# Sixteen steps' normed tiles: transposed by the DMA crossbar instead of TensorE

## The diff under test

The normed tiles lie in pairs (`xs_pair`, two buffers of two tiles; the three halo tiles get buffers of their own and are still transposed by TensorE, in `hx`). SyncE issues one transposing transfer for each pair, SBUF to SBUF, into `hR` (two buffers of 128 x 16 x 128 fp16); VectorE reads that and writes `hT`, in four operations of 256 columns a quarter. TensorE's `xt` is gone from the steps (`xt` remains in the FFN), the quarter order has `xd` in its place, and a tile's `square` waits for the transfer that frees its buffer. The semaphore of the `EB` load is merged into another.

```diff
 def order_a():
-    L = [("xt", 0, i) for i in range(4)]
+    L = [("xd", 0, i) for i in range(4)]
     for i in range(4):
-        L += [("v", 0, i), ("xt", 1, i)]
+        L += [("v", 0, i), ("xd", 1, i)]
     L += [("hx", i) for i in range(4)] + [("k", 0, i) for i in range(4)]
     for S in range(1, 12):
         for i in range(4):
-            L += [("xt", S + 1, i), ("v", S, i)] + lagged(S, i) + [("k", S, i)]
+            L += [("xd", S + 1, i), ("v", S, i)] + lagged(S, i) + [("k", S, i)]
...
     xs_mark = M.top
-    xs_ring = M.ring("xs", 8, [128, D], F16)
+    xs_pair = M.ring("xs", 2, [128, 2, D], F16)
+    xs_ring = [xs_pair[i // 2][:, i % 2, :] for i in range(4)]
+    hR_ring = M.ring("hR", 2, [128, 16, 128], F16)
...
+    xsh_ring = [M.nc.alloc_sbuf_tensor_at("xsh%d" % i, [128, D], F16, offset=over_mark + 4096 + 2048 * i).ap() for i in range(3)]
...
-    def xs_user(g):
-
-        o = g - 8
-        return ("xt", 4 * (o // 4) + 4) if o < 8 else ("hx", 4) if o < 11 else ("xt", 4 * ((o - 3) // 4) + 4)
+    def tile_of(g):
+
+        return g if g < 8 else g - 3
+
+    def xs_of(g):
+        return xsh_ring[g - 8] if 8 <= g < 11 else xs_ring[tile_of(g) % 4]
 
...
-            def xt(key):
-                S, i = key[1:]
-                if S == 16:
-                    return ft(key)
-                b = open_(ev, key).bitcast(F16).rearrange("p (a b) -> p a b", a=2)
-                if i == 0:
-                    pe.wait_ge(s_xs, tile_no(S, 3) + 1)
-                    if S == 0:
-                        pe.wait_ge(s_ini, 8)
-                for a in range(2):
-                    for t in range(4):
-                        kc = 2 * i + a
-                        ins = pe.transpose(out=b[:, a, t * 128:(t + 1) * 128],
-                                           in_=xs_ring[tile_no(S, t) % 8][:, kc * 128:(kc + 1) * 128], identity=ident_h)
-                ins.then_inc(s_mm["xt"], 1)
 
             def v(key):
                 S, i = key[1:]
                 b = open_(ev, key)
                 hT = hT_of(S)
-                if i == 0:
-                    pe.wait_ge(s_rd["xt"], 4 * S + 4)
-                    if S == 0:
-                        pe.wait_ge(s_w["v"], 16)
+                if i % 2 == 0:
+                    pe.wait_ge(s_hT, 4 * S + 2 + i)
+                if i == 0 and S == 0:
+                    pe.wait_ge(s_w["v"], 16)
...
             def square(g):
                 act.wait_ge(s_x[x_slot[g]], 16 * x_nth[g])
-                if g >= 8:
-                    kind, n = xs_user(g)
-                    act.wait_ge(s_mm[kind], n)
-                act.activation(out=xs_ring[g % 8], in_=x_ring[x_slot[g]], func=AF.Square,
+                if g >= 4 and not 8 <= g < 11:
+                    P = tile_of(g) // 2 - 2
+                    act.wait_ge(s_tr[P % 2], 16 * (P // 2 + 1))
+                act.activation(out=xs_of(g), in_=x_ring[x_slot[g]], func=AF.Square,
                                accum_out=st_ring[g % 8][:, 0:1]).then_inc(s_sq, 1)
 
...
-            def xt(key):
+            def xd(key):
                 S, i = key[1:]
-                if S == 16:
-                    return ft(key)
-                b = singles[ev.slot[key]].bitcast(F16).rearrange("p (a b) -> p a b", a=2)
-                dve.wait_ge(s_mm["xt"], ev.n[key])
-                for a in range(2):
-                    kc = 2 * i + a
-                    ins = dve.tensor_scalar(out=hT_of(S)[:, kc, 1:513], in0=b[:, a, :], scalar1=modc[:, 8 + kc:9 + kc],
-                                            scalar2=modc[:, kc:kc + 1], op0=ALU.mult, op1=ALU.add)
-                ins.then_inc(s_rd["xt"], 1)
+                P = 2 * S + i // 2
+                if i % 2 == 0:
+                    dve.wait_ge(s_tr[P % 2], 16 * (P // 2 + 1))
+                if i == 0 and S >= 14:
+                    dve.wait_ge(s_mm["q"], 4 * (S - 13))
+                elif i == 0 and S >= 2:
+                    dve.wait_ge(s_mm["k"], 4 * (S - 1))
+                raw = hR_ring[P % 2].rearrange("p (t k) c -> p t k c", t=2)
+                for kc in range(4 * (i % 2), 4 * (i % 2) + 4):
+                    c = 1 + 256 * (i // 2)
+                    ins = dve.tensor_scalar(out=hT_of(S)[:, kc, c:c + 256].rearrange("p (t c) -> p t c", t=2), in0=raw[:, :, kc, :],
+                                            scalar1=modc[:, 8 + kc:9 + kc], scalar2=modc[:, kc:kc + 1], op0=ALU.mult, op1=ALU.add)
+                ins.then_inc(s_hT, 1)
...
+            def turn(P):
+                sp.wait_ge(s_xs, 2 * P + 2 if P < 4 else 2 * P + 5)
+                if P >= 2:
+                    sp.wait_ge(s_hT, 2 * P - 2)
+                sp.dma_start_transpose(out=hR_ring[P % 2], in_=xs_pair[P % 2].rearrange("p t d -> p (t d)")).then_inc(s_tr[P % 2], 16)
+
+            for g in range(4, 6):
                 load_x(g)
+            turn(0)
+            for g in range(6, 8):
+                load_x(g)
+            turn(1)
+            for g in range(8, 10):
+                load_x(g)
+            turn(2)
+            load_x(10)
+            turn(3)
             for c in range(16, 19):
                 load_wm(c)
...
-            def xt(key):
+            def xd(key):
                 S, i = key[1:]
+                if 1 <= S < 15 and i % 2:
+                    turn(2 * S + 2 + i // 2)
                 if S >= 1 and i < 3 and 19 + 3 * (S - 1) + i < 48:
                     load_wm(19 + 3 * (S - 1) + i)
 
```

More of the change, by code:

```diff
@@ L21 @@
 WV = 552
-NO_PSUM = ("cf", "dg", "wo", "endA", "hs", "sq", "rs", "fs", "fx")
+NO_PSUM = ("xd", "cf", "dg", "wo", "endA", "hs", "sq", "rs", "fs", "fx")
 ROWS = (1, 2, 0) + tuple(range(3, NT))
@@ L142, in order_a @@
             if S < 15:
-                L.append(("xt", S + 1, i))
+                L.append(("xd", S + 1, i))
             for j, h in enumerate(heavy):
@@ L440, in build_program @@
     ev = Events(order_a(), SINGLE)
-    A_KINDS = ["hx", "xt", "v", "k", "q", "kt", "kv", "gt", "gc", "kvh", "kava", "qa", "o", "go", "sp", "sc", "po", "aT", "kvf"]
+    A_KINDS = ["hx", "v", "k", "q", "kt", "kv", "gt", "gc", "kvh", "kava", "qa", "o", "go", "sp", "sc", "po", "aT", "kvf"]
     B_KINDS = ["bq", "E", "S", "kvb", "Rf", "Rb", "hT", "op"]
@@ L470, in sem @@
             return stack.enter_context(nc.semaphore(name))
-        s_mm = {k: sem("mm_" + k) for k in A_KINDS + B_KINDS}
-        s_rd = {k: sem("read_" + k) for k in A_KINDS + B_KINDS}
+        s_mm = {k: sem("mm_" + k) for k in A_KINDS + B_KINDS + ["xt"]}
+        s_rd = {k: sem("read_" + k) for k in A_KINDS + B_KINDS + ["xt"]}
         s_const = sem("consts_loaded")
         s_ini = sem("consts_set")
-        s_eb = sem("eb_loaded")
+        s_hT = sem("hT_modulated")
         s_w = {k: sem("weights_" + k) for k in ("k", "v", "own")}
@@ L529, in build_program @@
         s_grp = [sem("group_loaded%d" % i) for i in range(2)]
+        s_tr = s_grp
+        TR = 256
         s_cfl = [sem("cf_loaded%d" % i) for i in range(3)]
@@ L572, in hx @@
                     pe.wait_ge(s_xs, 11)
+                    pe.wait_ge(s_ini, 8)
                 for a in range(2):
@@ L575, in hx @@
                         kc = 2 * i + a
-                        ins = pe.transpose(out=b[:, a, t * 128:(t + 1) * 128], in_=xs_ring[t][:, kc * 128:(kc + 1) * 128],
+                        ins = pe.transpose(out=b[:, a, t * 128:(t + 1) * 128], in_=xsh_ring[t][:, kc * 128:(kc + 1) * 128],
                                            identity=ident_h)
                 ins.then_inc(s_mm["hx"], 1)
-            def xt(key):
-                S, i = key[1:]
-                if S == 16:
-                    return ft(key)
-                b = open_(ev, key).bitcast(F16).rearrange("p (a b) -> p a b", a=2)
-                if i == 0:
-                    pe.wait_ge(s_xs, tile_no(S, 3) + 1)
-                    if S == 0:
-                        pe.wait_ge(s_ini, 8)
-                for a in range(2):
-                    for t in range(4):
-                        kc = 2 * i + a
-                        ins = pe.transpose(out=b[:, a, t * 128:(t + 1) * 128],
-                                           in_=xs_ring[tile_no(S, t) % 8][:, kc * 128:(kc + 1) * 128], identity=ident_h)
-                ins.then_inc(s_mm["xt"], 1)
             def v(key):
@@ L682, in kava @@
                 hT = hT_of(12 + u)
-                pe.wait_ge(s_rd["xt"], 4 * (12 + u) + 4)
+                pe.wait_ge(s_hT, 4 * (12 + u) + 4)
                 for kc in range(8):
@@ L740, in sc @@
                 pe.wait_ge(s_rd["kvh"], 1)
-                pe.wait_ge(s_eb, 16)
+                pe.wait_ge(s_cB, 16)
                 cs = slice((n % 4) * 128, (n % 4) * 128 + 128)
@@ L791, in endA @@
                 for kind in A_KINDS:
-                    pe.wait_ge(s_mm[kind], 64 if kind == "xt" else ev.total[kind])
+                    pe.wait_ge(s_mm[kind], ev.total[kind])
                 pe.sem_inc(s_endA, 1)
@@ L807, in E @@
                     pe.wait_ge(s_rd["sp"], 4)
```

(42 more changed lines are left out.)

## The computation

```
mod = silu(c) @ w_mod + b_mod
shift1, scale1, ... = split(mod, 6)
hmix = rms_norm(x, g_norm1) * (1.0 + scale1) + shift1
proj = hmix @ w_in
q_a, k_a, v_a, q_m, k_m, v_m, o_m, gates = split(proj, IN_SPLITS)
qk = silu(centred_dwconv(concat(q_m, k_m), conv_w, conv_b))
```

## Where the time went without the edit

| | before |
|---|---|
| time, median of 3 runs | 1333.87 us (1327.04 to 1335.98) |
| profiled execution: span of the slowest core | 1325.0 us |
| spans of the eight cores in it | 1308.3 to 1325.0 us |
| busy PE / DVE / ACT / POOL | 1105.7 / 637.2 / 575.6 / 430.0 us |

### Its profile

One profiled execution on the slowest core, in us unless ns is written; L12 is line 12 of the kernel. 1 busy time (PEld: TensorE's weight loads), 2 busy tenths in 40 slices (PEclk: granted clock), 3 DMA queues, 4 the chain that ended last, 5 costly groups with the idle time before them and its releaser, 6 DMA issues.

```text
span 1325.0 us, 26739 instructions; the slowest of 8 cores (1308.3 to 1325.0 us)
## 1 busy us (share of the span) xinstructions
PE 1105.7 (83%) x9319; PEld 816.1 (62%) x9376; DVE 637.2 (48%) x1241; ACT 575.6 (43%) x1147; POOL 430.0 (32%) x434
## 2 busy tenths in 40 slices
PE   0349888898988798897648778799999999999996
PEld 0238767787655455454445555577686868778683
DVE  3348767887563445445656757432222323223231
ACT  2367656676555464555445655322121312212120
POOL 1616756876532200100124445022231212223102
PEclk9979989999999899898879999999999999999999
DMA  9875885441599766623587876401010100101000
GB/s 295 222 235 176 207 218 181 153 169 64 123 145 151 113 143 114 138 62 108 153 277 246 279 258 197 204 4 64 1 65 1 64 33 33 65 1 64 1 33 32
DMA packets 47266, 168.78 MB, mean 127 GB/s; under 512 B 5280, under 2 KB 13088, under 8 KB 44192
## 3 DMA queue, kind: packets, MB, share of 16 engines
q1 hardware_dynamic: 40656, 126.81, 28.7%
q0 software_dynamic: 4752, 24.53, 13.1%
q10 hardware_dynamic: 1728, 15.73, 3.6%
HBM read 162.06 MB, written 46.82 MB: 158 GB/s over the span
## 4 chain that ended last, share of the span: by engine, by line
PE 61%; DMA 11%; issue 9%; DVE 8%; ACT 6%; POOL 3%; SPq 1%; ACTq 0%; DVEq 0%; POOLq 0%
PE psum L929 23%; PE psum L951 11%; PE psum L626 6%; DMA x<-xp 4%; PE psum L879 3%; PE psum L606 2%; PE psum L714 2%; DVE cv L1377 2%; PE psum L701 2%; PE psum L609 2%; DMA m_t<-m 2%; DMA qT_s<-qT_own 2%; POOL xs L1786 2%; PE psum L745 1%; ACT cv L1054 1%
## 5 line engine op out<-in xcount | busy, mean ns | idle before, releaser
L929 PE MATMUL psum<-hfT,Wfi 128*128 128x256 bf16 x2816 | 311.2, 273 | 3.1 <-DVE hfT L1690 3.1
L929 PEld LDWEIGHTS psum<-hfT,Wfi 128*128 128x128 bf16 x2816 | 274.9, 98 | 36.8 <-issue 3.8
L1726 DVE TENSOR_TENSOR gu<-psum,sg 128x256 bf16<-128x256 f32 x176 | 73.9, 423 | 208.1 <-ACT sg L1289 206.2
L1289 ACT ACTIVATE sg<-psum 128x256 f32<-128x256 f32 x176 | 66.4, 382 | 238.5 <-PE psum L929 238.1
L1786 POOL TENSOR_SCALAR xs<-x,st 128x1024 f16<-128x1024 f32 x55 | 161.7, 2941 | 9.7 <-POOL st L1780 9.7
L951 PE MATMUL psum<-Wfo,gu 128*128 128x512 bf16 x688 | 151.1, 379 | 0.8
L626 PE MATMUL psum<-hT,Wk 128*128 128x258 bf16 x1024 | 129.9, 282 | 9.2 <-DVE cv L1380 6.8
L951 PEld LDWEIGHTS psum<-Wfo,gu 128*128 128x128 bf16 x704 | 68.9, 98 | 81.3
L626 PEld LDWEIGHTS psum<-hT,Wk 128*128 128x128 bf16 x1024 | 100.8, 101 | 25.5 <-issue 10.0
L592 PE MATMUL psum<-ident_h,xs 128*128 128x128 f16 x512 | 42.5, 231 | 75.3 <-POOL xs L1786 53.1
L1937 POOL TENSOR_TENSOR xb<-tt,xb 128x1024 f32<-128x1024 f32 x12 | 28.2, 2348 | 226.5 <-DVE tt L1749 226.5
(11 more groups left out here) (245 smaller groups left out, 1843.2 us busy)
## 6 DMA issues: line engine op xcount, KB each, us to landing
x<-xp SPq DMA_DIRECT2D x67, 512.0 KB, 5.4
wm<-w_mod SPq DMA_DIRECT2D x32, 512.0 KB, 4.9
wfi_s<-w_fi POOLq DMA_DIRECT2D x16, 704.0 KB, 17.9
Wfi<-wfi_s ACTq DMA_DIRECT2D x8, 1408.0 KB, 9.5
xb<-xp SPq DMA_DIRECT2D x16, 512.0 KB, 5.0
out<-oo SPq DMA_DIRECT2D x16, 512.0 KB, 2.9
x_s<-xb SPq DMA_DIRECT2D x13, 512.0 KB, 5.7
Wfo<-wfo_s SPq DMA_DIRECT2D x2, 2816.0 KB, 14.9
```

Source lines behind the costliest of these rows:

```text
L929: ins = pe.matmul(banks[m % 4][:, half * 256:(half + 1) * 256], lhsT=Wfi[kc][:, c0:c0 + 128], rhs=hfT_ring[gi % 2][:, kc, :], start=(kc == ...
L1726: dve.tensor_tensor(out=gu[f], in0=banks[m % 4][:, 256:512], in1=sg_ring[m % 3], op=ALU.mult).then_inc(s_gu, 1)
```

## Timing with the edit

Change in run time: +2.5%.

The kernel with the crossbar transposes takes 1369.06 us (median of 4 runs) against 1331.94 us before; the ratio is 1.0254, with a 95% interval of 1.0204 to 1.0304. One of the four runs, 1400.64 us, was a slow one, with the cores of one die at a lower granted clock, and the ratio leaves it out: by the ratio the change costs some 34 us.

A forecast was written before the change was run, and what follows sets the result against it. TensorE was taken to bound the steady stretch's quarters, 5.39 us each, with VectorE close behind. The terms 20 + 4 - 8 gave 16 us gained, hence 1,318 us, between 1,288 and 1,360.

The forecast's parts named there:

- Transfers of 5 to 8 us, four of them in the way at 2 us each, 8 us lost in all: Steps 1 to 3, where x loads end the waits: new transfers share the engines with x; four at about 2 us, 8 us lost.
- The strongest way to the other side: Normed ring cut to two pairs: 15 us transfers would stretch eleven steps by 3.8 us each, near 1,360 us; slower by over 1%: 0.24.
- A gain of 20 us in steps 4 to 11: Projection steps 4 to 11: removing TensorE's transposes, 0.61 us a quarter, over 32 quarters gives 20 us.
- The modulation costs VectorE the same as before, 1.08 us a quarter, or less: VectorE's modulation, four 256-element ops from SBUF for two of 512 from PSUM: 1.08 us a quarter as before, less if SBUF reads faster.
- Steps 12 to 15, 4 us gained: Steps 12 to 15, longer and waiting for other things: their 12 remaining transposed quarters put at half, 4 us gained.

## Looking back

### Why the prediction was wrong

It forecast 1,318 us, 1.2% faster; the kernel took 1369.06 us against 1331.94, ratio 1.0254 (1.0204 to 1.0304).

**The main cause.** A transfer that transposes a pair of tiles landed in 3.7 us where nothing ran beside it, and took up to 57.8 us beside GpSimd's copies of the FFN weights in step 12. On the four cores that lost time SyncE's queue stood in its issue for 36.4 to 38.2 us, the x loads behind it came late too (8 to 24 us more in the chain of waits), and these cores lost 20 to 38 us between steps 12 and 13. With the 8 copies of that step left out the changed kernel took 1332.42 us, level with the kernel before (1.0001, interval 0.9971 to 1.0032); the kernel before gained nothing from the same edit (1.0026). With the copies of step 12 moved into steps 13 and 14, the stall moved to steps 14 and 15, and the kernel took 1391.94 us; on its slowest core a plain store beside the copies was part of that stall.

**Why these transfers suffer where a load of the same size does not.** The packets under 512 B rose from 5,280 to 71,840 a core: 66,560 more, which is 2,080 for each of the 32 transfers; 2,048 of them carry the 512 KB, 256 B each. An x load moves the same 512 KB in 128 packets of 4 KB. In the 38 us of the stall the copies' queue moved 4.34 MB in 856 packets of about 5 KB, and SyncE's queue 0.26 MB in 1,018 packets: about one for one, so bytes go with packet size. In the kernel before SyncE's queue moved 2.05 MB in the same stretch, in 550 packets beside the copies' 708, and the copies held the engines for 81%: about one for one again, with larger packets. The Trainium skill states in "DMA: Bandwidth & Descriptors", section "Queues, rings and completion order", that an engine serves its queues in turn, packet by packet; these counts agree with it. Seen from this side, a transpose beside a queue of large packets gets the share of its small ones. That is read from two traces: no run changed the size of the packets.

Point by point:

- *Transfers of 5 to 8 us, four of them in the way at 2 us each, 8 us lost in all.* This is the step that failed. The usual length was right (median to landing 6.2 us on the slowest core), and the loss in steps 0 to 5 was 6 us, close to it. But the estimate was put to steps 1 to 3 alone, where x loads stood in the chain, and not to step 12, though the DMA engines were full from 360 to 440 us before the change as well (share 1.01 and 1.00, the last column but one). The strongest way to the other side was seen in the right thing, a transfer longer than the ring of two pairs can bear, and in the wrong place: eleven steps by 3.8 us each, where it was one step by 38 us on the slowest core (89.1 us against a mean of 51.0 before). It was given the lesser chance.

```profile
360.00:400.00 40.00, 36.10 (x280) 24.41 (x282) 22.11 (x35) 22.78 (x36) 14.44 (x16) 0.96 1.01 147
400.00:440.00 40.00, 33.14 (x276) 21.32 (x278) 15.72 (x36) 18.31 (x28) 7.48 (x11) 0.87 1.00 142
```

- *A gain of 20 us in steps 4 to 11, from the 0.61 us that TensorE's transposes took in each quarter of a step.* In steps 5 to 12 the gain was 6.0 us in 28 quarters, 0.21 us each. TensorE's work did go; VectorE took over. It was busy 33.70 of 40 us before and 38.24 after. With half of the modulating operations left out (and the copies moved as above) a quarter took 4.83 us instead of 5.08, against 5.30 before the change. So much of the missing gain lay behind VectorE; with half the modulation the waits for transfers come next.
- *The modulation costs VectorE the same as before, 1.08 us a quarter, or less.* It costs more. In steps 5 to 12, mean of the eight cores, it held VectorE for 1.02 us a quarter before and 1.64 after: 0.62 us more, as much as TensorE was relieved of. The operations are longer beside GpSimd's norm. Across the slowest core one of 256 elements took 342 ns where no norm ran and 577 ns where one did; the one from PSUM in the kernel before took 539 ns for 512 elements with or without a norm. VectorE and GpSimd in one step of the kernel after (start, length): four operations take 1.11 us alone, and 1.88 us beside a norm, ending 0.08 us after it. No run took the norm away, so that it is the cause is read from the trace alone.

```profile
266.64 1.11 DVE L1342 TENSOR_SCALAR hT<-hR,modc 128x256 bf16<-128x256 f16 x4
...
272.05 1.88 DVE L1342 TENSOR_SCALAR hT<-hR,modc 128x256 bf16<-128x256 f16 x4
```

```profile
271.00 2.85 POOL L1781 TENSOR_SCALAR xs<-x,st 128x1024 f16<-128x1024 f32 x1 [0.17 <-POOL st L1775]
```

  The Trainium skill ("SBUF — State Buffer", section "Who interferes with whom") tells of a port pair that VectorE and GpSimd share: an operation of VectorE in a two-port mode and one of GpSimd wait for each other's whole instruction, while one with a single SBUF input outside these modes does not contend. The ends of the held operations agree with such a wait; three of the four beside the norm ran inside it at their usual length, which does not. No run shows in which mode they ran.
- *The start was not in the forecast's sum.* It lost 9.3 us. SyncE's queue of the kernel after, in the first 72 us: the first two transfers are issued among the weight and x loads and hold the queue for 10 and 12 us, where before the change TensorE transposed them as they were normed.

```profile
41.17 10.27 SPq L1970 DMA_TRANSPOSE hR<-xs  x1
51.55 1.77 SPq L1953 DMA_DIRECT2D x<-xp  x2
53.41 11.64 SPq L1970 DMA_TRANSPOSE hR<-xs  x1
```

  No run isolated this term. It is read from the trace alone.
- *Steps 12 to 15, 4 us gained.* Steps 13 to 15 gained 4.5 us, as no stall lay in them. The number fits; no run shows that it came of TensorE's transposes.

So without the stall the sum is 9.3 + 6.2 lost, and 6.0 + 1.4 (steps 12 to 13 on the cores without a stall) + 4.5 + 3.0 (behind step 15) gained: next to nothing, which is what the changed kernel showed without the copies of step 12. The 3.0 us are not to be counted on, as behind step 15 that run took 2.5 us more than the kernel before.

What stays open: which cores stall. In the profiled execution it was one of each pair 0-1, 2-3, 4-5 and 6-7, and in two further executions (1356.62 and 1374.31 us) one core of each pair was late too, not always the same. On the late cores the first copy of step 12 took 10.1 to 11.4 us to land, on the others 6.4 to 8.1 us, and there the first transfer of the step landed in 12 to 15 us. No run tells what decides it. Nor do packet counts explain all of the wait for the x loads: from 408 to 420 us on the slowest core only 26 packets of copied weights started, and 29 packets of x took 5.3 us each. And no run gave the loads a queue of their own, so what the transfer's own lateness costs and what its hold on the queue costs are not told apart.

### What to carry to other kernels

Before work is moved to DMA, look at each stage for what else holds the engines there, and count packets, not only bytes: beside copies in 5 KB packets, 512 KB in 2,080 small packets took up to 57.8 us to land, and 512 KB of x in 4 KB packets about 16. A long issue also holds what the same queue has to issue behind it, here two x loads, until the 38.2 us were over. When the busiest engine is relieved by 0.6 us a quarter, the gain can end at the next engine, and that engine's operations have to be priced with their new form and neighbours: here VectorE's rose by as much.

### What the runs showed of the hardware that was not expected

A transposing transfer of 512 KB from SBUF to SBUF appears as 2,080 packets, nearly all of 256 B, and holds SyncE's queue for 1.6 us at its best, 3.7 us to landing; an x load holds it for 0.3 us. Beside the copies a transposing transfer held the queue for up to 38.2 us. Over the 38 us of the stall about as many packets of SyncE's queue went as of the copies', 256 B beside 5 KB in the kernel after and 4 KB beside 5 KB in the kernel before. TensorE's granted clock was 0.50 over 400 to 440 us on the stalled core, the lower of its two levels (1.2 GHz); the engine was idle from 394 to 428 us. In the 40 us that followed the mean was 0.85.
